# Gated delta rule, preparation: sums of squares by TensorE, normalisation while leaving the banks

**Profiler page.** One profiled execution on the slowest core, in us unless ns is written; L12 is line 12 of the kernel. 1 busy time (PEld: TensorE's weight loads), 2 busy tenths in 40 slices (PEclk: granted clock), 3 DMA queues, 4 the chain that ended last, 5 costly groups with the idle time before them and its releaser, 6 DMA issues. The chain is left out here.

```text
span 4388.7 us, 62429 instructions
## 1 busy us (share of the span) xinstructions
PE 3844.7 (88%) x21144; PEld 3286.5 (75%) x21144; DVE 2761.6 (63%) x5876; ACT 1540.2 (35%) x3122; POOL 1688.2 (38%) x1460
## 2 busy tenths in 40 slices
PE   5787878999799879999957878799997998899998
PEld 3565867888688768888745658688896887688876
DVE  3225764554489876669932357545534898776798
ACT  2335332324321462224423353323343215622244
POOL 2341535645333214335432505355453332143453
PEclk8899988999899999999978999799998999999999
DMA  6333311115349649999753333111152595599997
GB/s 214 118 133 109 115 54 55 59 53 201 103 162 344 231 163 360 351 360 365 301 203 126 125 111 124 43 49 63 61 201 88 201 340 202 190 359 352 356 374 280
DMA packets 334640, 844.73 MB, mean 192 GB/s; under 512 B 30636, under 2 KB 122876, under 8 KB 331772
## 3 DMA queue, kind: packets, MB, share of 16 engines
q1 hardware_dynamic: 258324, 555.91, 35.8%
q0 software_dynamic: 73728, 268.47, 16.3%
q10 hardware_dynamic: 2304, 16.78, 0.9%
HBM read 803.73 MB, written 37.32 MB: 192 GB/s over the span
## 5 line engine op out<-in xcount | busy, mean ns | idle before, releaser
L2343 PE MATMUL bank<-work,weight_ring 128*128 128x256 f32 x4096 | 905.1, 379 | 1.8 <-ACT gates_z L2446 1.8
L2343 PEld LDWEIGHTS bank<-work,weight_ring 128*128 128x128 f32 x4096 | 777.6, 190 | 111.1 <-issue 2.1
L298 POOL TENSOR_TENSOR weight_ring_low<-weight_ring,weights_high 128x512 fp32r<-128x512 f32 x384 | 513.6, 1341 | 729.0 <-ACT weights_high L269 728.7
L269 ACT ACTIVATE weights_high<-weight_ring 128x512 fp32r<-128x512 f32 x384 | 239.9, 631 | 512.7 <-PE bank L323 272.2
L2359 PE MATMUL bank<-expert_low,expert_gates_split 128*128 128x512 f32 x1024 | 401.4, 392 | 0.0
L322 PE MATMUL bank<-weights_high,h_features_high 128*128 128x512 f32 x672 | 267.9, 399 | 38.0 <-POOL weight_ring_low L298 24.8
L2424 ACT ACTIVATE expert_high<-weight_ring 128x1024 fp32r<-128x1024 f32 x128 | 134.5, 1052 | 374.6 <-DMA weight_ring<-in_peer_v_dram 368.3
L323 PE MATMUL bank<-weights_high,h_features_low 128*128 128x512 f32 x672 | 264.4, 394 | 0.0
L326 PE MATMUL bank<-weight_ring_low,h_features_high 128*128 128x512 f32 x672 | 264.0, 393 | 0.0
L2618 DVE TENSOR_TENSOR expert_gates_split<-work,expert_gates_split 128x256 fp32r<-128x256 f32 x256 | 108.7, 425 | 243.8 <-ACT expert_gates_split L2432 239.5
L339 PE MATMUL bank<-h_features_high,weights_high 128*128 128x384 f32 x640 | 219.3, 343 | 20.2 <-POOL weight_ring_low L298 10.1
(11 more groups left out here) (434 smaller groups left out, 9168.9 us busy)
## 6 DMA issues: line engine op xcount, KB each, us to landing
weight_ring<-in_peer_u_columns_dram SPq DMA_DIRECT2D x256, 512.0 KB, 6.4
weight_ring<-in_peer_v_dram SPq DMA_DIRECT2D x256, 512.0 KB, 5.9
weight_ring<-in_w_in_dram SPq DMA_DIRECT2D x160, 512.0 KB, 5.3
weight_ring<-in_w_mod_dram SPq DMA_DIRECT2D x32, 1024.0 KB, 5.3
weight_ring<-in_branch_blocks_dram SPq DMA_DIRECT2D x48, 512.0 KB, 3.6
weight_ring<-in_w_mod_dram SPq DMA_DIRECT2D x32, 512.0 KB, 6.6
work<-in_gate_blocks_dram SPq DMA_DIRECT2D x32, 512.0 KB, 3.8
weight_ring<-in_peer_wq_dram SPq DMA_DIRECT2D x32, 512.0 KB, 5.6
```

Source lines behind the costliest of these rows:

```text
L269: nc.scalar.activation(WH[:, k % HIGHS, :], RW[:, j, k, :], ACT.Copy).then_inc(s["high"], 1)
L298: ops.tensor_tensor(RWL[:, j, k, :], RW[:, j, k, :], WH[:, k % HIGHS, :].bitcast(F32), ALU.subtract)\
L2343: mm = nc.tensor.matmul(PS[4 + p % 2][:, b * DENSE:(b + 1) * DENSE], UR[:, q % RB, k * P:(k + 1) * P], HTF[:, k, :], start=(k == 0), stop= ...
```

**Old kernel.**

- time, median of 3 runs: 4387.17 us
- time of the profiled execution: 4390.53 us
- its span in the profile: 4388.7 us
- busy share TensorE / VectorE / ScalarE / GpSimd: 88% / 63% / 35% / 38%
- first layer's preparation: first transpose to last VectorE instruction: 616.84 to 663.41 us
- TensorE's granted clock, share of full, 570 to 603 us: 1.00
- the same, 616 to 627, 627 to 638, 638 to 661 us: 0.66, 0.68, 0.70
- the same, 661 to 685, 685 to 720 us (the scan's beginning): 0.65, 0.90

**Reference program.**

```python
def l2norm(x):
    xf = x.astype(F32)
    return (xf * lax.rsqrt(jnp.sum(xf * xf, axis=-1, keepdims=True) + EPS)).astype(x.dtype)

g_qkv = jax.nn.silu(centred_dwconv(g_qkv, lw['gdn_conv']))
g_q, g_k, g_v = jnp.split(g_qkv, [G_HEADS * G_DK, 2 * G_HEADS * G_DK], axis=-1)
g_q = l2norm(g_q.reshape(B, L, G_HEADS, G_DK))
g_k = l2norm(g_k.reshape(B, L, G_HEADS, G_DK))
g_log = -jnp.exp(lw['gdn_A_log']) * jax.nn.softplus(g_a + lw['gdn_dt_bias'])
g_beta = jax.nn.sigmoid(g_b)
# in gdn_scan: q * G_DK ** -0.5, g = cumsum(g_log)
```

**Modification.** The three small loads of rows move into the stage before. The squares are taken by ScalarE from `YC` (channels x tokens); TensorE sums them over the channels with a stationary matrix of 16 columns that is one in one column and zero elsewhere, so that 16 products of 384 columns add up in one bank, one row per head. Those 16 rows are turned to tokens. Query and key blocks are turned to tokens only then, and VectorE multiplies them by the reciprocal length while it takes them out of the bank; the turn back follows group by group in other banks. Value blocks are copied out by VectorE. The multiplication of the gates by GpSimd waits for the first normalised group. An unused product (`NEGG`) goes.

```diff
--- before.py
+++ after.py
@@ -1110,7 +1110,7 @@
         def stage_gdn_project(l):

             s = signals(STREAM + "abhigh ablow"
-                        " banks_free done taps tapcopy conv silu zdone abload abdone chain")
+                        " banks_free done taps tapcopy conv silu zdone rows abdone chain")
             CB = UP[:, 3200:3200 + 8 * TOK].rearrange("p (b n) -> p b n", b=8)
             SEGMENTS = ((0, SEQ), (SEQ, TOK))
             WC = UP[:, 6400:6656]
@@ -1122,7 +1122,11 @@
                 @block.sync
                 def _(sp):
                     sp_weights(sp, s, lambda n: w_in[l, :, :, ds(n * CHUNK + COL_GDN, CHUNK)], chunks, 0, True)
+                    sp.dma_start(AL, I["gdn_A_log"][l].rearrange("d h -> (d h)").partition_broadcast(P)).then_inc(s["rows"], 16)
+                    sp.dma_start(DTB, I["gdn_dt_bias"][l].rearrange("d h -> (d h)").partition_broadcast(P)).then_inc(s["rows"], 16)
+                    sp.dma_start(NWG, I["gdn_norm"][l].partition_broadcast(P)).then_inc(s["rows"], 16)
                     sp_weights(sp, s, lambda n: w_in[l, :, :, ds(n * CHUNK + COL_GDN_Z, CHUNK)], zchunks, chunks)
+                    sp.wait_ge(s["rows"], 48)

                 @block.gpsimd
                 def _(pool):
@@ -1215,31 +1219,33 @@
         BTA = SM[:, 48:96].rearrange("p (t n) -> p t n", t=TILES)
         GC = SM[:, 96:144].rearrange("p (t n) -> p t n", t=TILES)
         EG = SM[:, 144:192].rearrange("p (t n) -> p t n", t=TILES)
-        NEGG = SM[:, 192:240].rearrange("p (t n) -> p t n", t=TILES)
         EKD = SM[:, 240:288].rearrange("p (t n) -> p t n", t=TILES)
         EGL = SM[:, 288:336].rearrange("p (t n) -> p t n", t=TILES)
+        AL, DTB, NWG = SM[:, 712:728], SM[:, 728:744], SM[:, 744:872]

         def stage_gdn_prepare(l):
-            s = signals("rows states weighted chain turned copied squares root normed back backcopy aexp spin spexp glog sums"
-                           " exponents exps beta fill")
-            SQ = RING[:, 0:2048]
-            AL, DTB = SM[:, 336:352], SM[:, 352:368]
-            T1, T2, T3, T4 = [RING[:, 2048 + 48 * n:2096 + 48 * n].rearrange("p (t n) -> p t n", t=TILES) for n in range(4)]
-            T5 = RING[:, 2240:2288].rearrange("p (t n) -> p t n", t=TILES)
+            s = signals("states weighted chain v_turned v_copied turned squares picks summed rows_out summed_tokens mean root normed back backcopy aexp spin"
+                        " spexp glog sums exponents exps beta fill")
+            SQ = RING[:, 0:2 * G_HEADS * TOK].rearrange("p (b n) -> p b n", b=2 * G_HEADS)
+            T1, T2, T3, T4, T5 = [RING[:, 6144 + 48 * n:6192 + 48 * n].rearrange("p (t n) -> p t n", t=TILES) for n in range(5)]
             RN = SM[:, 640:688].rearrange("p (t n) -> p t n", t=TILES)
-            NWG = SM[:, 384:512]
+            VGROUPS = G_HEADS // 4
+            GROUPS = 2 * VGROUPS
+            HEADS2 = 2 * G_HEADS
+            SUMS = PS[5][0:HEADS2, 0:TOK]
+            SUMROWS = RING[0:HEADS2, 6400:6400 + TOK]
+            TOKEN_SUMS = PS[4][:, 0:HEADS2 * TILES]
+            PICK = RING[:, 6800:6800 + 2 * HEADS2 - 1]
+
             with nc.Block(no_gpsimd_drain=True) as block:
                 @block.gpsimd
                 def _(pool):
-                    pool.wait_ge(s["rows"], 48)
+                    pool.wait_ge(s["normed"], 1)
                     zg = Zf.rearrange("p (g n) -> p g n", n=G_DV)
                     nc.gpsimd.tensor_tensor(zg, zg, bc(NWG, TILES * G_HEADS), ALU.mult).then_inc(s["weighted"], 1)

                 @block.sync
                 def _(sp):
-                    sp.dma_start(AL, I["gdn_A_log"][l].rearrange("d h -> (d h)").partition_broadcast(P)).then_inc(s["rows"], 16)
-                    sp.dma_start(DTB, I["gdn_dt_bias"][l].rearrange("d h -> (d h)").partition_broadcast(P)).then_inc(s["rows"], 16)
-                    sp.dma_start(NWG, I["gdn_norm"][l].partition_broadcast(P)).then_inc(s["rows"], 16)
                     for d in range(2):
                         sp.dma_start(SST[:, d * G_HEADS:(d + 1) * G_HEADS, :],
                                      I["state_gdn"][0, l, d].rearrange("h k v -> k h v")).then_inc(s["states"], 16)
@@ -1248,95 +1254,150 @@

                 @block.tensor
                 def _(pe):
+                    def values(n):
+
+                        t, half = divmod(n, VGROUPS)
+                        if n >= 4:
+                            pe.wait_ge(s["v_copied"], n - 3)
+                        for k in range(4):
+                            mm = nc.tensor.transpose(PS[n % 4][:, k * P:(k + 1) * P],
+                                                     YC[:, 2 * G_HEADS + 4 * half + k, t * P:(t + 1) * P], ID)
+                        mm.then_inc(s["v_turned"], 1)
+
+                    for n in range(4):
+                        values(n)
+                    for b in range(2 * G_HEADS):
+                        pe.wait_ge(s["squares"], b + 1)
+                        if b == 0:
+                            pe.wait_ge(s["picks"], 1)
+                        mm = nc.tensor.matmul(SUMS, PICK[:, HEADS2 - 1 - b:2 * HEADS2 - 1 - b], SQ[:, b, :],
+                                              start=(b == 0), stop=(b == HEADS2 - 1))
+                        if b == HEADS2 - 1:
+                            mm.then_inc(s["summed"], 1)
+                        if b == 7:
+                            pe.wait_ge(s["glog"], 1)
+                            for t in range(TILES):
+                                for d in range(2):
+                                    nc.tensor.matmul(PS[6][:, t * 16 + d * 8:t * 16 + d * 8 + 8],
+                                                     TRI[:, TRI_LO if d else TRI_UP, :], GLG[:, t, d * 8:d * 8 + 8],
+                                                     start=True, stop=True)
+                                last = nc.tensor.matmul(PS[7][:, t * 16:t * 16 + 16], TRI[:, TRI_ONE, :], GLG[:, t, :],
+                                                        start=True, stop=True)
+                            last.then_inc(s["sums"], 1)
+                    for n in range(4, TILES * VGROUPS):
+                        values(n)
+                    pe.wait_ge(s["rows_out"], 1)
                     for t in range(TILES):
-                        for b in range(QBLK // 4):
-                            n = t * (QBLK // 4) + b
-                            if n >= 4:
-                                pe.wait_ge(s["copied"], n - 3)
-                            for k in range(4):
-                                mm = nc.tensor.transpose(PS[n % 4][:, k * P:(k + 1) * P], YC[:, 4 * b + k, t * P:(t + 1) * P], ID)
-                            mm.then_inc(s["turned"], 1)
-
-                    pe.wait_ge(s["glog"], 1)
-                    for t in range(TILES):
-                        for d in range(2):
-                            nc.tensor.matmul(PS[6][:, t * 16 + d * 8:t * 16 + d * 8 + 8], TRI[:, TRI_LO if d else TRI_UP, :],
-                                             GLG[:, t, d * 8:d * 8 + 8], start=True, stop=True)
-                        mm = nc.tensor.matmul(PS[7][:, t * 16:t * 16 + 16], TRI[:, TRI_ONE, :], GLG[:, t, :], start=True, stop=True)
-                    mm.then_inc(s["sums"], 1)
-                    pe.wait_ge(s["copied"], TILES * QBLK // 4)
-                    for t in range(TILES):
-                        pe.wait_ge(s["normed"], t + 1)
-                        for b in range(4):
-                            n = 4 * t + b
-                            if n >= 4:
-                                pe.wait_ge(s["backcopy"], n - 3)
-                            for k in range(4):
-                                g = 4 * b + k
-                                mm = nc.tensor.transpose(PS[n % 4][:, k * P:(k + 1) * P], TMK[:, t, g * P:(g + 1) * P], ID)
-                            mm.then_inc(s["back"], 1)
+                        mm = nc.tensor.transpose(TOKEN_SUMS[:, HEADS2 * t:HEADS2 * (t + 1)], SUMROWS[:, t * P:(t + 1) * P],
+                                                 ID[0:HEADS2, 0:HEADS2])
+                    mm.then_inc(s["summed_tokens"], 1)
+
+                    def turn(n):
+
+                        t, b = divmod(n, GROUPS)
+                        if n >= 4:
+                            pe.wait_ge(s["normed"], n - 3)
+                        else:
+                            pe.wait_ge(s["v_copied"], TILES * VGROUPS)
+                        for k in range(4):
+                            mm = nc.tensor.transpose(PS[n % 4][:, k * P:(k + 1) * P], YC[:, 4 * b + k, t * P:(t + 1) * P], ID)
+                        mm.then_inc(s["turned"], 1)
+
+                    def turn_back(n):
+
+                        t, b = divmod(n, GROUPS)
+                        pe.wait_ge(s["normed"], n + 1)
+                        if n >= 2:
+                            pe.wait_ge(s["backcopy"], n - 1)
+                        for k in range(4):
```

(94 more changed lines are left out.)

**After the run.** New time over old: 0.9926, so faster.

| | before | changed |
|---|---|---|
| time, median | 4387.31 us (4 runs, 4385.9 to 4394.48) | 4355.36 us (4 runs, 4353.66 to 4360.84) |
| ratio, 95% interval | | 0.9926, 0.991 to 0.9941 |
| span of the profiled execution | 4388.7 us | 4351.8 us |
| preparation, layer 1 and layer 2 | 47.84 and 48.11 us | 32.84 and 33.21 us |

The preparation is taken here from ScalarE's last copy of the stage ahead to GpSimd's first instruction of the scan, in both kernels by the same two instructions. It lost 15.0 and 14.9 us, 29.9 in all. The two profiled executions differ by 36.9 us, so 7.0 us of their difference lie outside it.

The account below looks back on a forecast made before the run. The prediction took the preparation's chain of short steps, 46.6 us a layer, to bound the kernel. Transposes, products, hand-offs, groups and last copy ended at 654.5 instead of 663.4 us; twice 9 us saved gave 4369 us, between 4356 and 4383.

Parts of the forecast that it names:

- The chain and its obstacles: Preparation, 46.6 us a layer: one chain of short steps; row loads, a 6.52 us VectorE step and log decays take its first 18 us.
- what the chain loses the kernel loses: End of the preparation: every engine waits there, so time saved on its chain is saved by the kernel; 9 us a layer.
- the products stand on the path in the place of VectorE's squares: Preparation: 16 TensorE products of 384 columns replace VectorE's 14 us of squares and sums; 1.56 us each at low clock, 0.78 at full.
- the sum for a layer: Preparation, first transposes to last copy: steps added up to an end at 654.5 us instead of 663.4.
- Products with the cumulative sums: TensorE in the preparation, after the 16 first transposes: 15 us a layer.
- the hand-offs from sums to reciprocal lengths: Preparation, between the products and the groups of transposes: 5 us a layer.
- the groups with the last copy: End of the preparation: 12 groups of eight transposes, about 1.0 us each at full clock, and 2 us for the last copy.
- a start 0.7 us later than forecast: Preparation: the 16 first transposes on TensorE were forecast to end at 620.5 us, with the products following.
- the clock's rise: TensorE in the preparation: full clock after some 5 us of dense transposes, so about two products at the low clock.
- The way to a slower kernel: Preparation: clock stays low, products 25 us, groups 22 us, stage ends near 674, about 4408 us; slower given 0.05.
- The rival that the clock made the gain: Rival set for filling TensorE's gap before the turn back: clock worth 12 us or more, below 4375 us; no chance given.

**Why the prediction was wrong.**

The forecast was 4369 us, between 4356 and 4383; measured were 4355.36. The main cause of the outcome: the preparation of the delta rule became 15.0 and 14.9 us shorter in the two layers, 29.9 in all, in a kernel that gained 32.0 us. Two things did it together. The chain of short steps that the preparation is starts at once, and nothing on it stands still any more beside GpSimd's multiplication of the gates, because VectorE scales the tiles as they leave the banks, where the multiplication does not hold it up. With the row loads early and the gates put behind VectorE's long steps, squares and scaling left as they were, the preparation lost 20.0 us, and the kernel 13.6. With the gates placed where the change puts them, but the scaling still from memory to memory, the preparation lost 9.8, less than the 12.0 that the row loads gave alone.

Point by point:

- The chain and its obstacles were right. That the stage was one chain held up by the row loads and by a VectorE step that stood still for 6.5 us beside GpSimd was shown by runs: with the row loads moved alone the kernel before took 4371.97 us in place of 4387.31, and the changed kernel with the gates back at the start took 4370.78 in place of 4355.36. That what the chain loses the kernel loses held to 4 us in all comparisons but one: with the gates behind VectorE's long steps it was 13.6 us for 20.0. The Trainium skill, "SBUF — State Buffer", section "Who interferes with whom", says that a VectorE instruction with two inputs in SBUF, the memory beside the banks, contends with a GpSimd instruction that reads it, that whoever starts first holds the shared ports to its end, and that with at most one such input, outside the two-port modes, VectorE is not held. The traces agree: with both inputs in SBUF a tile took 8.79 us in place of 2.28 and GpSimd 8.67 in place of 6.67; with one input in a bank eight scalings took 4.98 us, and GpSimd's multiplication 6.75; with the multiplication at the start the same eight took 4.98 as well. The step of 6.52 us in the kernel before has one input, so the rule for two does not cover it, and no row shows whether it ran in a two-port mode.
- That the products stand on the path in the place of VectorE's squares was right: doubling them cost 21.4 us.
- The step that failed is the sum for a layer, from the first transposes to the last copy, in three sizes, all too large. Products with the cumulative sums were put at 15 us and took 12.7 (621.2 to 633.9); the hand-offs from sums to reciprocal lengths at 5 and took 3.6 (633.9 to 637.5); the groups with the last copy at 14 and took 11.6 (637.5 to 649.1). That is 6.1 us too much in each layer, against a start 0.7 us later than forecast; the stage's work ended at 649.1 in place of 654.5 us. The gain was put at 9 us a layer and was 15.0; 4387.2 less 29.9 would have been 4357.3, near the range's low end of 4356. What took the time out of the range, 4355.36, lies outside the preparation, where the sum had nothing, and is less than the changed kernel's own spread (4353.66 to 4360.84).
- Behind the sizes stood the clock, the pace in a row, and rounding. I had read the clock's rise from the copies as some 5 us of dense transposes, and so gave two products to the low clock, 1.6 us of the 6.1. In the changed kernel the granted clock was 0.52 in the 3.5 us of the first transposes and 1.00 from the first product on, and held through the hand-offs. A product took 0.67 us; the 0.78 came from a single product's duration, which holds more than its share in a row of products (eight in 5.33 us): 1.8 us over 16. The cumulative sums beside them, left 1.0 us of the 15, took 2.0. A group took 0.87 us, and the 1.0 was a half of 8 x 0.23, which is 0.92, rounded up. The 5 us for the hand-offs had no row behind them.
- The way to a slower kernel, a clock that stays low through products and groups, did not come: the stage ran at 0.94. When a pause came ahead of the products, in the run with the gates at the start, eight of them took 8.02 us in place of 5.33 (granted clock 0.50 in the first 4 us), so the danger was real, but small.
- The rival that the clock made the gain is not borne out for the preparation: with the gap of 11.5 us in the kernel before filled by 88 transposes that nothing uses, it lost 4.8 of the 29.9 us, and the kernel 7 to 8.6.

What stays open. No run moved the squares alone or the scaling alone. Over the best placement of the side work that was run, the two are worth 9.9 us of the preparation, and 19.4 us of the time (4374.79 against 4355.36). In the traces half of the 9.9 lies ahead of the scaling (23.0 us from the stage's start to the scaling with the gates behind, 20.4 in the changed kernel) and half behind it (15.0 and 12.5 us); of the half behind, 1.9 us in a layer is VectorE's last step standing until the gates are done.

What lies outside the preparation goes, as far as the traces show, with TensorE's clock at the scan's beginning. The first part of the scan took 53.8 and 53.6 us in the two layers before and 50.4 and 49.2 in the changed kernel, 7.7 us less in all, where the profiled executions differ by 7.0 outside the preparation. In its first 30 us the granted clock was 0.68 before and 0.81 and 0.83 in the changed kernel. With the gates behind VectorE's long steps it was 0.67, and that part took 53.7 and 53.6 us; in the five other kernels that were run it was 0.75 to 0.83, and 48.0 to 51.5 us. Since 0.78 and 49.4 us came with the row loads alone too, this change is not shown to be what keeps the clock up, and why it stayed low in the two others is open.

**What to carry to other kernels.**

Look for an element step of some tens of columns that takes microseconds, and for another engine's work beside it; here it was GpSimd's, and the cure was to move that work to a place where VectorE reads from a bank. Moving it beside a memory-to-memory step only moves the wait: row loads and gates moved so were worth 9.8 us of the preparation, less than the row loads alone (12.0), while the gates put behind that step made it 20.0. When work moves to TensorE, size it by its pace in a row and by the clock that the work just ahead of it leaves, not by one product in a cold stretch.

**What was not expected of the hardware.**

TensorE's clock fell while the engine was fully busy. In the changed kernel's stage ahead it did 72 products of 32 columns back to back, first at the granted clock 1.00 (604 to 607 us), then at 0.52, near the lower of its two levels (1.2 GHz), with 10.00 us busy of 10.00:

```profile
604.00:607.00 3.00, 2.67 (x25) 2.71 (x25) 0.00 (x0) 0.37 (x1) 0.00 (x0) 1.00 0.00 0
607.00:617.00 10.00, 10.00 (x50) 9.95 (x49) 0.00 (x0) 0.00 (x0) 0.00 (x0) 0.52 0.00 0
```

Then came 16 transposes of 128 columns, 3.5 us at 0.52, and from the first wide product behind them the granted clock was 1.00. Where a pause of 4.51 us lay behind the same 16 transposes, it was 0.50 in the first 4 us of the products, and eight of them took 8.02 us in place of 5.33.
